# The joints after a norm: row tile 0's share of the next panel's products issued ahead of row tile 1's norm

### What is the reference?

```python
def post_norm(x, sub, g, b):
    return layer_norm(DN_ALPHA * x + sub, g, b)

h = x
for layer in range(2):
    if layer == 1:
        shared = nsa_shared_kv(h, kv_w, ...)
    h = post_norm(h, 0.5 * swiglu(h, w1, w3, w2), ln_g[layer, 0], ln_b[layer, 0])
    if layer < 1:
        mix = chunked_sgu_mixer(h, ...)      # starts with h @ w_in
    else:
        mix = nsa_mixer(h, shared, ...)      # starts with h @ w_qg
    h = post_norm(h, mix, ln_g[layer, 1], ln_b[layer, 1])
    h = post_norm(h, 0.5 * swiglu(h, ...), ln_g[layer, 2], ln_b[layer, 2])
```

### What was edited?

At six of the joints (all but the one after the first `PostNorm` and the final norm) tile 0's columns of the next panel are multiplied right after tile 0 is turned and split, high and low parts, in 48 matmuls of 128 columns (`TileAhead`). After tile 1 is turned, 48 more of 128 columns do its share. The stand-ins between the turns go, but for the first three or four. In `PostNorm` VectorE adds the first half of tile 1 before it normalises tile 0, and where there is a `TileAhead` it writes tile 0's two low parts before it normalises tile 1; the first of the two holds for all six uses of the class. In `RmsNorm` both of tile 0's high parts and both of its low parts come before tile 1's squares and scaling. The stage after takes over the `TileAhead` through `k.ahead` or `before.begun`. The diff, cut to its core:

```diff
+class TileAhead:
+
+
+
+    def __init__(self, k, begin, apart):
+        self.k, self.begin, self.apart = k, begin, apart
+
+    def ready(self, pe):
+        g = self.begin.g
+        pe.wait_ge(self.k.w.used[g % RING], g // RING + 1)
+
+    def products(self, pe, i, chunks=range(DC)):
+
+        k, b = self.k, self.begin.b
+        parts = k.split_parts if self.begin.parts is None else self.begin.parts
+        wh, wl = (parts[:, b, q, :].rearrange("p (c n) -> p c n", c=DC) for q in range(2))
+        rows = slice(i * P, (i + 1) * P)
+        for j in range(2):
+            bank, at = (j, i * P) if self.apart else (0, j * SEQ + i * P)
+            own = slice(j * P, (j + 1) * P)
+            for c in chunks:
+                first = i == 0 and c == 0 and (j == 0 or self.apart)
+                out = k.psum[:, bank, at:at + P]
+                pe.matmul(out, wh[:, c, own], k.xT.hi[:, c, rows], start=first, stop=False)
+                pe.matmul(out, wl[:, c, own], k.xT.hi[:, c, rows], start=False, stop=False)
+
+    def with_low(self, pe, i):
+
+        k, b = self.k, self.begin.b
+        parts = k.split_parts if self.begin.parts is None else self.begin.parts
+        wh = parts[:, b, 0, :].rearrange("p (c n) -> p c n", c=DC)
+        for j in range(2):
+            bank, at = (j, SEQ + i * P) if self.apart else (0, j * SEQ + i * P)
+            for c in range(DC):
+                ins = pe.matmul(k.psum[:, bank, at:at + P], wh[:, c, j * P:(j + 1) * P], k.xT.lo[:, c, i * P:(i + 1) * P],
+                                start=False, stop=(i == 1 and c == DC - 1 and (j == 1 or self.apart)))
+        return ins
...
     near, far = range(DC // 2), range(DC // 2, DC)
-    if before.turn is None:
+    if before.begun:
+        before.turn(pe, near)
+        before.turn(pe, far)
+        pe.wait_ge(before.highed[0], 3 - before.ahead)
+        before.begun.products(pe, 1, near)
+        pe.wait_ge(before.highed[0], 4 - before.ahead)
+        before.begun.products(pe, 1, far)
+    elif before.turn is None:
         banks()
         if before.highed:
             pe.wait_ge(*before.highed)
...
         for j in range(2) if x_on_right else (1,):
             high(j, far)
     before.rows_low(pe)
+    if before.begun:
+        return before.begun.with_low(pe, 1)
...
-        for i in range(TILES):
-            x = k.x[:, i, :]
-            sums = [stat[:, 6 * n, i:i + 1] for n in range(2)]
-            mean = stat[:, 1, i:i + 1]
-
-            def add(n):
-                own = x[:, self.halves[n]]
-                dve.wait_ge(self.tile_done, 2 * i + n + 1)
-                dve.scalar_tensor_tensor(own, own, DN_ALPHA, k.psum[:, 2 * i + n, :], ALU.mult, ALU.add, accum_out=sums[n]
-                                         ).then_inc(self.summed, 1)
-            add(0)
-            dve.wait_ge(self.summed, 2 * i + 1)
-            dve.tensor_scalar(mean, sums[0], -1.0 / D, None, ALU.mult).then_inc(self.negated, 1)
-            add(1)
-            dve.wait_ge(self.summed, 2 * i + 2)
-            dve.wait_ge(self.negated, 2 * i + 1)
-            dve.scalar_tensor_tensor(mean, sums[1], -1.0 / D, mean, ALU.mult, ALU.add).then_inc(self.negated, 1)
+
+        def add(i, n):
+            own, mean = k.x[:, i, self.halves[n]], stat[:, 1, i:i + 1]
+            dve.wait_ge(self.tile_done, 2 * i + n + 1)
+            dve.scalar_tensor_tensor(own, own, DN_ALPHA, k.psum[:, 2 * i + n, :], ALU.mult, ALU.add,
+                                     accum_out=stat[:, 6 * n, i:i + 1]).then_inc(self.summed, 1)
+            dve.wait_ge(self.summed, 2 * i + n + 1)
+            if n == 0:
+                dve.tensor_scalar(mean, stat[:, 0, i:i + 1], -1.0 / D, None, ALU.mult).then_inc(self.negated, 1)
+            else:
+                dve.wait_ge(self.negated, 2 * i + 1)
+                dve.scalar_tensor_tensor(mean, stat[:, 6, i:i + 1], -1.0 / D, mean, ALU.mult, ALU.add).then_inc(self.negated, 1)
+
+        def centre(i):
             dve.wait_ge(self.negated, 2 * i + 2)
-            dve.scalar_tensor_tensor(accumulated(k, i), x, stat[:, 1, i:i + 1], gains[:, 0, :], ALU.add, ALU.mult
+            dve.scalar_tensor_tensor(accumulated(k, i), k.x[:, i, :], stat[:, 1, i:i + 1], gains[:, 0, :], ALU.add, ALU.mult
                                      ).then_inc(self.gained, 1)
+
+        def normalise(i):
             dve.wait_ge(self.rooted, i + 1)
             dve.reciprocal(stat[:, 4, i:i + 1], stat[:, 3, i:i + 1]).then_inc(self.recip, 1)
             dve.wait_ge(self.gained, i + 1)
...
             for n, cols in enumerate(self.halves):
                 dve.scalar_tensor_tensor(k.x[:, i, cols], k.psum[:, 2 * i + n, :], stat[:, 4, i:i + 1], gains[:, 1, cols],
                                          ALU.mult, ALU.add).then_inc(self.normed, 1)
+        add(0, 0)
+        add(0, 1)
+        centre(0)
+        add(1, 0)
+        normalise(0)
+        add(1, 1)
+        centre(1)
+        if self.ahead:
+            self.low(dve, 0)
+            self.low(dve, 1)
+        normalise(1)
         if self.begin:
-            for b in range(4):
+            for b in range(2 if self.ahead else 0, 4):
...
             turn_chunks(pe, self.k, self.k.x[:, 0, :], 0, self.banks, 4, self.normed)
             stand_in(pe, self.k, 3)
-            if self.which != 0:
+            if self.ahead:
+                self.ahead.ready(pe)
+                pe.wait_ge(self.highed, 1)
+                self.ahead.products(pe, 0, range(DC // 2))
+                pe.wait_ge(self.highed, 2)
+                self.ahead.products(pe, 0, range(DC // 2, DC))
+                pe.wait_ge(self.written, 2)
+                self.ahead.with_low(pe, 0)
+            elif self.which != 0:
                 pe.wait_ge(self.negated, 2 * TILES)
                 stand_in(pe, self.k, 7)
                 pe.wait_ge(self.rooted, 2)
                 stand_in(pe, self.k, 4)
             if self.last:
                 self.turn_last(pe, range(DC))
-                stand_in(pe, self.k, 8)
+                stand_in(pe, self.k, 8, 3)
...
         scale(0)
         add(1)
         self.low(dve, 0)
+        self.low(dve, 1)
         scale(1)
-        for b in range(1, 4 if self.same else 2):
+        for b in range(2, 4 if self.same else 2):
             self.low(dve, b)
     def scalar(self, act):
...
         act.activation(self.warm[:, :], k.eps[:, 0:1], ACT.Sqrt)
         squares(0)
         self.high(act, 0)
+        self.high(act, 1)
         squares(1)
-        for b in range(1, 4 if self.same else 2):
+        for b in range(2, 4 if self.same else 2):
             self.high(act, b)
     def turn_last(self, pe, chunks):
...
     def tensor(self, pe):
         turn_chunks(pe, self.k, self.rows[0], 0, self.banks, 4, self.normed)
         stand_in(pe, self.k, 4)
-        pe.wait_ge(self.added, 2)
-        stand_in(pe, self.k, 6)
-        pe.wait_ge(self.rooted, 2)
-        stand_in(pe, self.k, 4)
+        self.ahead.ready(pe)
+        pe.wait_ge(self.highed, 1)
+        self.ahead.products(pe, 0, range(DC // 2))
+        pe.wait_ge(self.highed, 2)
+        self.ahead.products(pe, 0, range(DC // 2, DC))
+        pe.wait_ge(self.written, 2)
+        self.ahead.with_low(pe, 0)
     def ends(self):
         self.k.before = Before((self.tile_done, TILES), (self.highed, 4), (self.written, 4), ((self.written, 1),),
-                               turn=self.turn_last)
+                               turn=self.turn_last, begun=self.ahead)
+        self.k.ahead = None if self.same else self.ahead
...
         copied, joined = ([k.sig.new() for _ in range(2)] for _ in range(2))
-        norm = PostNorm(k, ctx, split, gains, which, 3 * UNITS, final, last=compress is not None)
+        ahead = None if split.before else k.ahead
+        norm = PostNorm(k, ctx, split, gains, which, 3 * UNITS, final, last=compress is not None,
+                        apart=False if which in (2, 3) else None)
...
                 if u == 0 and n == 0 and split.before:
                     ins = high_first(pe, split.before, out, operands, True, True)
+                elif u == 0 and n == 0 and ahead:
+                    ahead.products(pe, 1)
+                    ins = ahead.with_low(pe, 1)
...
-        norm = PostNorm(k, ctx, split, gains, 1, slots, squares=v[:, :, 0:D], last=True)
+        norm = PostNorm(k, ctx, split, gains, 1, slots, squares=v[:, :, 0:D], last=True, apart=True)
...
+            if m == 0:
+                ahead.products(pe, 1)
+                ahead.with_low(pe, 1).then_inc(split.eaten, 1)
+                return
```

More of the change, by code:

```diff
@@ L312, with __init__ @@
 class Before:
-    def __init__(self, splits_eaten, highed=None, written=None, banks_read=(), parts=None, turn=None, ahead=0):
+    def __init__(self, splits_eaten, highed=None, written=None, banks_read=(), parts=None, turn=None, ahead=0,
+                 begun=None):
         self.splits_eaten, self.highed, self.written, self.banks_read = splits_eaten, highed, written, banks_read
```

(24 more changed lines are left out.)

### Where does the old version spend its time?

The page is one execution under the profiler, slowest core; times in us unless marked ns, Lnnn a source line. Parts: engine busy times, 40 slices in busy tenths (PEclk is TensorE's granted clock), DMA queues, the critical chain, the costliest instruction groups (busy, mean ns, idle before and its releaser), DMA issues. The chain is left out here.

```text
span 2233.5 us, 37259 instructions
## 1 busy us (share of the span) xinstructions
PE 2197.0 (98%) x14678; PEld 1964.0 (88%) x14678; DVE 1568.6 (70%) x2935; ACT 1170.0 (52%) x2008; POOL 33.9 (2%) x20
## 2 busy tenths in 40 slices
PE   8999999999999999999999999999999999999998
PEld 8987889999999998888888889988889788888887
DVE  7975659999889976666666557766657465776655
ACT  6643454555554455565555455545544544585544
POOL 0100000010000000000000000000000000000000
PEclk9999999999999999999999999999999999999999
DMA  7418425555444456666655556536455655404552
GB/s 275 151 46 189 170 93 174 181 178 170 144 150 143 150 171 192 194 194 193 194 189 212 190 190 240 191 127 232 176 200 191 248 186 192 175 34 175 184 204 97
DMA packets 78310, 389.98 MB, mean 175 GB/s; under 512 B 9771, under 2 KB 12715, under 8 KB 49868
## 3 DMA queue, kind: packets, MB, share of 16 engines
q1 hardware_dynamic: 76684, 383.33, 49.3%
q0 software_dynamic: 1040, 4.19, 1.5%
q10 hardware_dynamic: 432, 0.33, 0.0%
HBM read 382.57 MB, written 5.24 MB: 174 GB/s over the span
## 5 line engine op out<-in xcount | busy, mean ns | idle before, releaser
L256 DVE TENSOR_TENSOR split_slots<-ring,split_slots 128x1024 fp32r<-128x1024 f32 x402 | 475.3, 1227 | 118.4 <-ACT split_slots L247 118.2
L247 ACT ACTIVATE split_slots<-ring 128x1024 fp32r<-128x1024 f32 x402 | 402.3, 1054 | 149.3 <-PE banks L400 123.3
L3107 PE MATMUL banks<-x_transposed,split_slots 128*128 128x512 f32 x1360 | 478.4, 395 | 0.3 <-PEq L464 0.3
L409 DVE SCALAR_TENSOR_TENSOR expert_lo<-ring,expert_hi 128x512 fp32r<-128x512 f32 x512 | 353.4, 697 | 165.7 <-ACT expert_hi L404 164.6
L404 ACT ACTIVATE expert_hi<-ring 128x512 fp32r<-128x512 f32 x512 | 324.0, 634 | 252.5 <-PE banks L400 252.5
L3108 PE MATMUL banks<-x_transposed,split_slots 128*128 128x256 f32 x1360 | 381.5, 281 | 0.0
L3107 PEld LDWEIGHTS banks<-x_transposed,split_slots 128*128 128x128 f32 x1360 | 255.3, 188 | 60.4 <-issue 0.5
L398 PE MATMUL banks<-x_transposed,expert_hi 128*128 128x256 f32 x1024 | 293.9, 287 | 2.5 <-DVE expert_lo L409 2.5
L399 PE MATMUL banks<-x_transposed,expert_hi 128*128 128x256 f32 x1024 | 287.8, 281 | 0.0
L400 PE MATMUL banks<-x_transposed,expert_lo 128*128 128x256 f32 x1024 | 287.7, 281 | 0.0
L3108 PEld LDWEIGHTS banks<-x_transposed,split_slots 128*128 128x128 f32 x1360 | 256.4, 189 | 1.5
(11 more groups left out here) (491 smaller groups left out, 4020.5 us busy)
## 6 DMA issues: line engine op xcount, KB each, us to landing
ring<-in_ffn_w SPq DMA_DIRECT2D x132, 1024.0 KB, 4.8
ring<-in_peer_u SPq DMA_DIRECT2D x128, 512.0 KB, 3.5
ring<-in_peer_v SPq DMA_DIRECT2D x128, 512.0 KB, 3.6
ring<-in_w_in SPq DMA_DIRECT2D x16, 1024.0 KB, 6.0
ring<-in_sgu_w_in SPq DMA_DIRECT2D x16, 1024.0 KB, 4.8
ring<-in_peer_wq SPq DMA_DIRECT2D x8, 1024.0 KB, 7.3
ring<-in_sgu_w_out SPq DMA_DIRECT2D x8, 1024.0 KB, 4.9
ring<-in_kv_w SPq DMA_DIRECT2D x6, 1024.0 KB, 4.8
```

The costliest lines, as they stand in the source:

```text
L247: act.activation(self.parts[:, b, 0, p], self.k.w.slot(g)[:, p], ACT.Copy).then_inc(self.high_done, 1)
L256: ins = dve.tensor_tensor(self.parts[:, b, 1, p], self.k.w.slot(g)[:, p], self.parts[:, b, 0, p].bitcast(F32), ALU.subtract)
L409: return dve.scalar_tensor_tensor(dst, src, scale, hi.bitcast(F32), ALU.mult, ALU.subtract)
L3107: pe.matmul(out(j, slice(0, 2 * SEQ)), lh, k.xT.both[:, c, :, :], start=(c == 0), stop=False)
```

### How long did it take before?

| | us |
| --- | --- |
| median of 3 runs | 2235.57 |
| lowest, highest | 2235.31, 2238.03 |
| span of the profiled execution | 2233.5 |
| TensorE matmul busy | 2197.0 (98%) |
| TensorE weight load busy | 1964.0 (88%) |
| VectorE busy | 1568.6 (70%) |
| ScalarE busy | 1170.0 (52%) |
| granted TensorE clock | full speed in all 40 slices |

### Faster or slower?

Slower: a run takes 0.77% more time than it did.

The kernel with the change takes 2253.36 us (median of four runs, 2252.88 to 2254.07) against 2236.69 us for the kernel before in the same measurement: a ratio of 1.0077, with a 95% interval of 1.0066 to 1.0089. The profiled execution has a span of 2252.0 us against 2233.5 us, 18.5 us more, with the same work on VectorE (1569 us busy in both) and 176 more matmuls on TensorE.

A forecast was written before the change was run, and what follows sets the result against it. At the changed joints TensorE was taken to wait only for row tile 1's norm. Losses of 4 x 2.9 + 2 x 2.4, plus 0.5 us each at two norms, made 17 us: 2252 us, 8 times in 10 between 2228 and 2268.

The forecast's parts named there:

- The pace, told from lengths of weight loads: New 128-column matmuls at the joints: each brings its own weight load, 0.85 ns a column, so a pace of about 0.11 us.
- The gap: PostNorm joints with a block: tile 0's 48 matmuls last 5.3 us, ending at 2044.6 and delaying tile 1; 2.9 us lost each.
- The two RMS joints: The two block joints with the RMS norm lose perhaps 2.4 us each, having no new addition in front.
- VectorE's order: PostNorm: a 0.8 us addition precedes tile 0's normalisation; for the order alone 0.5 us each at first joint and final norm.
- The strongest rival to this account: Theory B of the experiments: VectorE's new order in PostNorm is the main cost, most of the 17 us; no chance given.
- the sum: Loss over all joints: 4 x 2.9 + 2 x 2.4, and 0.5 us each at first joint and final norm: 17 us.
- The other side: At the joints loads overlap more, pace 0.06 us, tile 0's block fits the gap; near 2227 us; faster given 0.20.

### Why was the prediction right?

The forecast was slower, 2252 us; measured were 2253.4 us, 17 us above the kernel before. A joint here is the stretch from a norm to the first products of the next stage, whose rows come in two tiles of 128.

The main cause of the outcome is the pace of the short matmuls. A matmul of 128 streaming columns with 128 weight columns starts every 0.112 us, one of 256 columns every 0.119 us, so cutting the 48 matmuls of a panel into 96 nearly doubles TensorE's work at a joint (10.8 us against 5.7). With 64 weight columns and the same 128 streaming ones the pace was 0.060 us, and the kernel took 2234.2 us, 19 us less; with 128 weight columns and 64 streaming ones the pace stayed at 0.11 us. So the weight columns set it and not the streaming ones, and that they do it through the load follows from the sizes, as the load's length grows by 0.85 ns a column and the pace by 0.81. The new blocks with VectorE's old order took 2248.1 us, 12.3 us more than the kernel before; the new order adds the other 5.3 of 17.6 us.

- **The pace, told from lengths of weight loads.** The argument was that loads of 16, 48 and 128 weight columns last 94, 121 and 189 ns, 0.85 ns a column, so 128 columns need 0.109 us and no matmul that brings its own load can come faster than about 0.11. Measured: 0.112 us. The trace agrees in the slope, 0.85 ns a column, and the two paces of 0.112 and 0.060 us lie 5 and 7 ns above what the formula gives; the records of the loads themselves are longer, 189 to 192 ns for 128 columns. In the Trainium skill, the section "Back-to-back issue gap" of the same page has about 81 ns a matmul for a stream of pairs of load and matmul at 128 streaming columns; these fp32r pairs took 112 ns, and the measurement decides.
- **The gap.** The forecast was that tile 0's block of 48 matmuls lasts 5.3 us, doesn't fit between the turns of the two tiles, and so holds up tile 1: 2.9 us lost at a joint. The block lasted 5.6 us at the last joint (2054.36 to 2059.9), where the kernel before had 3.6 us between the turns, filled with products nobody reads. TensorE turned tile 1 about 2.3 us after its first half was normalised, where it had been 0.2. The joint lost 2.74 us, and 2.7 to 2.8 us at three of the four PostNorm joints with a block. The mechanism was right, and its terms were off by little and in both directions: counted from the centring of tile 0, the block was to start after 5.96 us and started after 5.48; turn and split of tile 1 took 1.15 us behind the block and not 1.4; the second block took 5.6 us and not 5.3. That the total came within 0.2 us is partly luck.
- **The two RMS joints.** Forecast 2.4 us each; measured 2.7 and 1.7 us, together 0.4 us off. Nothing was worked out for them from rows, and no run here took them apart.
- **VectorE's order.** The change puts an addition, and a wait for its sums, ahead of tile 0's normalisation. Forecast 0.5 us each where it acts alone; measured 0.6 us at the first PostNorm and 0.2 at the final norm. The order alone in the kernel before cost 3.2 us, 0.6 to 0.7 us at a joint and 0.2 at the end. The strongest rival to this account, that the order is the main cost, fell with that. The order matters more with the blocks than without: taking it back there gave 5.3 us. Some 3.9 of them lie at the four PostNorm joints with a block, 0.9 to 1.0 us each with the clock left out, as the block starts 0.9 us sooner.
- **What the sum missed.** The terms add up to 17.4 us, the profiled executions differ by 18.5. The joint ahead of the attention took 4.5 us and not 2.9. 1.5 us of it are TensorE's clock, which in the profiled execution fell to 1.2 GHz after TensorE had waited 1.08 us for VectorE. The forecast had no term for the clock. What brought it down stays open: with VectorE's old order TensorE waited 1.08 us at the same place and kept its full clock, and the executions differ (two of the four of this kernel show a mean of 0.999 like the kernel before, two 0.998). With 0.6 us ahead of the first norm that no changed line explains, 2.1 us came that nobody forecast, and the forecast terms came out 1.0 us lower than forecast.
- **The other side.** The way to a faster kernel was a pace of 0.06 us and a time near 2227 us. The run with half of the weight columns is that case, and took 2234.2 us: no gain that can be measured. The forecast of that branch gave every joint 1.4 us. The trace shows 0.6 to 2.3 us won at five joints, but 3.5 us lost at the one ahead of the attention, where TensorE, done early, waits 3.55 us for VectorE's splits of the next panels and loses its clock, and 1.0 us lost at the joint where only the order changed. At the last joint TensorE waits 0.84 us for VectorE's split of the next weights. So even loads half as long would not have paid here: behind the weight loads VectorE's splits are the next limit.

### What carries over to other kernels?

Moving part of a product into a gap pays only if it fits into the gap and leaves less behind it: count weight loads, not columns. Here a matmul with 128 fp32r weight columns costs 0.112 us for 128 rows and 0.119 us for 256, so after half of the rows was moved ahead, the other half took 5.6 us where the whole had taken 5.9. Splitting by chunks (half of the contraction for all rows) would by this count not double the work, but at these joints it can't start before tile 1 is normalised; no run here tried it. How much a load costs can be read from a trace that has no such matmul yet: compare the lengths of loads with few and with many weight columns. And a step put ahead of another in an in-order queue brings its own wait along, so a wait for sums that had been hidden behind the normalisation then stands in front of it.

### What did the runs show of the hardware beside that?

- With the streaming columns halved at the same pace of 0.11 us the granted clock fell in or behind the blocks of all six joints, at the last one to 0.52 for 10 us, and the kernel took 37 us more than with 128 columns (one execution). With 128 columns the clock stayed full behind five of these six. In the 10 us ahead of the fall at the last joint the rows have TensorE busy for 9.75 us, so their busy time didn't tell what the clock would do.
- A matmul of 256 streaming columns has about the same pace with 48 weight columns as with 128: 0.117 us in the gates' products of the kernel before (1946.45 to 1947.27 us, seven steps) and 0.119 us at the joints. So at 256 columns the load isn't what sets the pace, at 128 it is, and with 128 weight columns the two limits lie close together. That is why halving the columns gains only 0.007 us a matmul.
- A load of 64 weight columns lasts 135 ns and one of 128 columns 192 ns, and the paces behind them are 0.060 and 0.112 us: 57 ns more for the load, 52 ns more for the pace. By these two pairs the whole length of a load isn't what it costs in a stream; the part that grows with the columns is.
- The granted clock fell in single profiled executions in code that no kernel here had changed: to 0.81 for some us behind the experts with VectorE's new order alone, to 0.72 there with the old order under the blocks, and not at all there before and after the change. It moved a span by 1.5 us each time.
